# Loading the first three tiles of x from ScalarE's queue in an eight-core encoder kernel

**Trace summary.** One profiled execution on the slowest core, in us unless ns is written; L12 is line 12 of the kernel. 1 busy time (PEld: TensorE's weight loads), 2 busy tenths in 40 slices (PEclk: granted clock), 3 DMA queues, 4 the chain that ended last, 5 costly groups with the idle time before them and its releaser, 6 DMA issues.

```text
span 569.0 us, 9607 instructions; the slowest of 8 cores (566.5 to 569.0 us)
## 1 busy us (share of the span) xinstructions
PE 554.3 (97%) x3970; PEld 504.5 (89%) x3970; DVE 340.7 (60%) x614; ACT 208.1 (37%) x359; POOL 52.5 (9%) x65
## 2 busy tenths in 40 slices
PE   8999989999999999999999999999999999999996
PEld 7777967877898778799999999999999999999884
DVE  2678887889889667671455555000433155588893
ACT  3873423333441422243533333001001254454582
POOL 0000000000000000003100000111000300055550
PEclk9999999999999999999999999999999999999999
DMA  7968401121520104059999999999999889644570
GB/s 183 330 187 272 100 0 38 38 74 38 184 66 10 39 0 149 0 143 320 339 342 340 340 337 329 297 338 339 326 342 354 327 275 286 215 149 149 166 241 37
DMA packets 20715, 114.36 MB, mean 201 GB/s; under 512 B 2624, under 2 KB 4288, under 8 KB 11456
## 3 DMA queue, kind: packets, MB, share of 16 engines
q1 hardware_dynamic: 20672, 113.76, 62.2%
HBM read 109.03 MB, written 0.52 MB: 193 GB/s over the span
## 4 chain that ended last, share of the span: by engine, by line
PE 83%; DVE 8%; ACT 5%; DMA 2%; issue 1%; SPq 1%; DVEq 0%; ACTq 0%
PE PS L679 36%; PE PS L443 12%; PE PS L497 11%; PE PS L658 9%; PE PS L548 3%; PE PS L615 3%; PE PS L516 2%; DMA Xr<-x 2%; PE PS L716 2%; PE PS L718 2%; PE PS L717 2%; DVE Xr L1040 1%; DVE Kb L1106 1%; ACT XGh L804 1%; ACT Sc L847 1%
## 5 line engine op out<-in xcount | busy, mean ns | idle before, releaser
L679 PE MATMUL PS<-XG,ring 128*128 128x134 f32 (+2 forms) x1792 | 204.6, 276 | 1.3 <-issue 1.1
L679 PEld LDWEIGHTS PS<-XG,ring 128*128 128x128 f32 x1792 | 203.4, 190 | 1.9 <-issue 1.9
L1214 DVE SCALAR_TENSOR_TENSOR T<-raw,par,T 128x132 f32<-128x132 f32 (+1 forms) x176 | 68.8, 438 | 10.3 <-ACT T L937 7.6
L937 ACT ACTIVATE T<-raw,par 128x132 f32<-128x132 f32 (+1 forms) x88 | 41.8, 492 | 48.1 <-DVE raw L1202 48.1
L1202 DVE TENSOR_TENSOR raw<-PS,Rm 128x134 f32<-128x134 f32 (+1 forms) x88 | 24.5, 291 | 57.7 <-PE PS L679 43.1
L658 PE MATMUL PS<-H,ring 128*128 128x132 f32 (+1 forms) x480 | 54.7, 276 | 0.5 <-DVE XO L1183 0.5
L658 PEld LDWEIGHTS PS<-H,ring 128*128 128x128 f32 x480 | 54.2, 190 | 0.8 <-issue 0.8
L497 PE MATMUL PS<-Wvh,XGh 128*128 128x512 f32 x128 | 52.6, 411 | 0.1
L497 PE MATMUL PS<-Wvh,XGl 128*128 128x512 f32 x128 | 50.1, 391 | 0.0
L497 PE MATMUL PS<-Wvl,XGh 128*128 128x512 f32 x128 | 50.0, 391 | 0.0
L443 PE MATMUL PS<-XGh,Wkh 128*128 128x512 f32 x128 | 43.5, 401 | 1.7 <-ACT Wkh L807 1.5
(11 more groups left out here) (131 smaller groups left out, 731.9 us busy)
## 6 DMA issues: line engine op xcount, KB each, us to landing
ring<-up SPq DMA_DIRECT2D x44, 1024.0 KB, 23.2
ring<-cin SPq DMA_DIRECT2D x8, 1536.0 KB, 37.5
ring<-down SPq DMA_DIRECT2D x8, 1408.0 KB, 28.5
ring<-rows SPq DMA_DIRECT2D x22, 512.0 KB, 4.3
Wvr<-wv SPq DMA_DIRECT2D x4, 1024.0 KB, 12.9
rot<-rot SPq DMA_DIRECT2D x32, 128.0 KB, 2.3
Xr<-x SPq DMA_DIRECT2D x6, 512.0 KB, 12.2
Wkr<-wk SPq DMA_DIRECT2D x6, 512.0 KB, 3.4
```

What stands on the lines that cost most here:

```text
L679: ins = pe.matmul(bank(b)[:, 0:W - 2 * s], ring[u % SLOTS][:, c:c + P], XG[:, kt, own(s)], start=kt == 0, stop=kt == KT - 1)
L937: act.activation(T[p % 2][kind][:, 0:n - 2], raw[p % 2][kind][:, 1:n - 1], ACT.Identity, bias=ffn_col(l, p, kind, 3), scale=ffn_col(l, p, ...
L1214: dve.scalar_tensor_tensor(out=t, in0=raw[p % 2][kind][:, off:off + n - 2], scalar=ffn_col(l, p, kind, c), in1=t, op0=ALU.mult, op1=ALU.ad ...
```

**Timings so far.**

- median of 3 runs: 620.94 us (570.73 to 662.43)
- profiled execution, device time: 570.83 us
- its span, slowest core (core 6): 569.0 us
- spans of cores 0 to 7: 568.3, 566.5, 567.9, 566.6, 568.8, 566.5, 569.0, 566.7 us
- granted clock, mean by core: 0.997 to 1.000
- TensorE busy: 554.3 us (97%)
- VectorE, ScalarE, GpSimd busy: 340.7, 208.1, 52.5 us
- mean DMA rate: 201 GB/s

**Reference program.**

```
h = rms_norm(x, attn_norm_g[a])
q, k, v = jnp.split(h @ w_qkv, 3, axis=-1)
...
o = rms_norm(o, subln_g) * (1.0 - lambda_init)
x = x + o.reshape(B, S, N_HEADS * V_DIM) @ w_o
h = rms_norm(x, ffn_norm_g[i])
x = x + conv_ffn(h, ffn_w_up[i], ffn_conv_w[i], ffn_conv_b[i], ffn_w_down[i])
```

**Modification.** The three `load_x` calls for tiles 0, 1 and 2 leave SyncE's list. The same five transfers (four of 256 KB and one of 512 KB) are issued by ScalarE as the first instructions of its list, ahead of its table load. Sources, destinations, sizes and semaphores are the same. SyncE's list is now `par`, the four parts of the key weights in a row, x tiles 3 to 7, and then as before.

```
@@ sync
             sp.dma_start(par[:, 0:C_FFN], params_in[:, 0:C_FFN]).then_inc(gains_in, 16)
             load_wk_part(0, slice(0, WK_FIRST), wk_first_landed[0])
-            load_x(0)
             load_wk_part(1, slice(0, WK_FIRST), wk_first_landed[1])
-            load_x(1)
             load_wk_part(0, slice(WK_FIRST, D), wk_landed[0])
-            load_x(2)
             load_wk_part(1, slice(WK_FIRST, D), wk_landed[1])
             for kt in range(3, KT):
                 load_x(kt)
@@ scalar
+            for kt in range(3):
+                n = S // len(x_landed[kt])
+                for i, landed in enumerate(x_landed[kt]):
+                    act.dma_start(Xr[:, kt, i * n:(i + 1) * n], x_in[kt, :, i * n:(i + 1) * n]).then_inc(landed, 16)
             act.preload_act_table_set("natural_log_exp_and_others")
             act.wait_ge(gains_in, 16)
```

**Estimate beforehand.** The kernel was taken as bound by the second `Wvl`'s start on the slowest core plus 535.4 us: 33.57 + D 1.7 − G 1.3 = 34.0, span 569.4, plus 1.8 gives 571.2 us; range 569.2 to 573.1.

**Effect.** Run time stayed within half a per cent, down by 0.2%.

The changed kernel takes 570.72 us (median of 22 runs), the kernel before 571.88 (median of 22); the ratio is 0.998, interval 0.9973 to 0.9987, so it is 1.1 us faster, with 0.7 to 1.5 as the interval. The profiled execution took 570.37 us with a span of 568.5; before it was 570.83 and 569.0. A second comparison on another occasion gave 0.9979 (0.9968 to 0.9990). All of this is far inside the 2% at which a change counts here. The forecast was 571.2, in a range of 569.2 to 573.1: the time lies in the range, on the other side of the kernel before than the forecast.

What follows compares the result with a forecast made beforehand.

Steps and rivals of the forecast that it cites:

- What bounds the kernel: Whole kernel: span is the start of the second `Wvl` on the slowest core, 33.57 us, plus 535.4 us.
- SyncE's five issues fewer, ScalarE's five more: Issue lists at the start: SyncE's loss saves nothing by itself; ScalarE's 2.3 us of added issues cost 0.
- the cover: ScalarE's wait for tile 0 hides its later readiness by 1 us or more; without it the cost is 2.3 us.
- a sign of being wrong: Wrong if ScalarE's table load ends after tile 0 landed, or tile 2 lands well ahead of tile 3.
- G: Dead time at the start: first-packet waits of weights and x paid at once in two queues, landings 1.3 us earlier.
- D: Order of the bytes: tile 2 lands beside tile 3, so ScalarE's work on it comes late, costing 1.7 us.
- TensorE: TensorE's start: tile 2's product 1.1 to 1.5 us later, sum of squares 0.5 to 0.9 late, but covered, counted 0.
- the forecast's case: At TensorE, the sum of the squares, at 45.03 us before, would be 0.5 to 0.9 us late.
- the cover of TensorE's list: End of TensorE's list: its 0.5 us wait for queries and VectorE's 0.4 us delay together cover 0.9 us.
- rival A: At the start: it gains and tile 2 isn't held up, D 0.3 or less; 569.8 us; chance 0.22.
- Rival B: ScalarE's wait for tile 2: no dead time saved, G 0, tile 2 late; 572.7 us; chance 0.18.
- Rival C: Tile 2's landing: ScalarE's queue is the weaker one, D 3.5; 573.0 us, or 574.3 with G 0; chance 0.08.

Runs made afterwards that it cites:

- the touch of x: Kernel before plus one transfer: 64 bytes of each row of tile 0, 8 KB, issued first by ScalarE into an unread buffer; 571.02 us, ratio 1.000.
- one queue, tile 2 ahead of head 1's rest: Kernel before with all loads from SyncE, rest of head 0's weights before tile 1, then tile 2, rest of head 1's, tile 3; 570.88 us, 1.0006.
- tile 2 back: Changed kernel with tile 2 back in SyncE's list between the two rests of the key weights; 569.06 us, 0.9961 to the kernel before; repeated 569.09 us, 0.9968.
- the one-queue kernel with tile 3 first: Kernel before with all loads from SyncE, in the order two evenly served queues would mix them, tile 3 ahead of tile 2; 574.18 us, ratio 1.0047.

**Why the prediction was right or wrong.**

*What bounds the kernel.* Right, and the part that carried the rest. On every core of all twelve profiles the end of the span is the start of the second `Wvl` plus 535.0 to 536.0 us, over starts from 30.4 to 40.5.

*SyncE's five issues fewer, ScalarE's five more: nothing.* Right. ScalarE waits 2.10 us for tile 0 behind its table load on core 5. On cores 1, 2, 4 and 7 tile 0 landed at 3.6 to 4.2, before the load was done, so the cover was gone there. The prediction had named this as a sign of being wrong; it cost nothing, as ScalarE then waited 2.1 to 2.6 us for the first weights.

*G, 1.3 us.* The size held on the slowest core: tile 3 at 16.7 against 17.96 is 1.3. That is luck, as the reason failed. It was "a wait that the first packets of each new source pay", paid side by side in two queues. In the changed kernel the first packets of x pay none, the pause comes afterwards and holds weights and x alike, and core 4 still has its gap at zero, which was to be gone; the touch of x gained nothing (1.000). The late cores contradict it in the kernel before already: on cores 0, 2 and 6 it is the first weights that are held, from 3.0 us on, for 1.4 to 2.1 us. In its place the runs show that a second queue evens out the cores. Tile 3 landed, over the eight cores of each profile, at

| us | earliest | mean | latest |
|---|---|---|---|
| before | 15.5 | 16.6 | 18.0 |
| one queue, tile 2 ahead of head 1's rest | 14.6 | 16.1 | 17.8 |
| changed kernel | 15.4 | 16.0 | 16.8 |
| the same again | 14.5 | 15.3 | 16.8 |
| tile 2 back | 14.3 | 15.2 | 15.7 |
| the same again | 14.6 | 15.1 | 15.4 |

The spans of more executions say the same. In 49 of the kernel before, the two cores of a pair (0-1, 2-3, 4-5, 6-7) ended over 1 us apart in 167 of 196 cases; in the changed kernel in 41 of 108, with tile 2 back in 8 of 48. On most of the late cores at most 24 KB had moved by 4 us, where the changed kernel has 169 KB or more on every core of both its profiles; core 4 before is an exception, with 152 KB and a late tile 3. Why one queue leaves one core of a pair behind, these runs don't say.

*D, 1.7 us.* This is the term that was mis-sized, and it turned the sign. Tile 2 did become what the chain waits for, as the prediction put it. But ScalarE began on tile 3 at 17.50 where tile 3 had landed at 16.7, so D was 0.8. I gave ScalarE's queue a lead of 0.3 us, from the issue times; it was 1.2 at tile 2, since tile 0 ran ahead of all weights: its packets went out from 1.9 to 2.8 us on, and SyncE's queue had the 16 KB of gains, in rows of 128 bytes, until 2.7 to 4.0. A tile 2 well ahead of tile 3 was a sign of being wrong too. With D at 0.8 and G at 1.3 the sum is 33.57 + 0.8 − 1.3 = 33.1, and 33.06 was measured. Putting tile 2 back measured the term by itself, 0.6 to 1.1. Two slips of the working move no term: the rates of core 6 from 2.0 to 6.5 us sum to 801, not 862, and 2192 KB stood up to tile 2, not 2208.

*TensorE.* The zero was right, the way to it only in part. On core 5 the first key product came at 9.31, not near 8.5, as it waits for the weights; tile 2's came 0.4 later than before (16.39 against 16.02), where 1.1 to 1.5 was given, since tile 2 landed earlier than assumed; and the sum of the squares began at 44.63, 0.4 earlier instead of 0.5 to 0.9 later. Core 7 is the forecast's case, with the sum at 45.66, and its span still ends 535.5 us after `Wvl`: the cover of TensorE's list held.

*The rivals.* The measured 570.72 lies between the forecast and rival A (569.8), whose step, tile 2 not held up, is half true. It also lies within the 570.2 to 572.0 that the forecast was given, with a start of `Wvl` that moved the other way. Rival B, no dead time saved, has against it that tile 0's first half landed at 7.04 at the latest, not at 8.65 or later, and that a second queue is worth 2.2 to 2.6 us with nearly the same order. The rule of the Trainium skill (DMA: Bandwidth & Descriptors, Issuing engines are not separate DMA queues), by which only issue time is saved, would leave about the 0.9 us by which x is issued earlier; at the start of this kernel more was measured, 0.9961 against 1.0006. The measurement decides. Rival C, ScalarE's queue the weaker one, didn't happen, but it is real: issues 1.7 to 2.4 us later are enough to bring it about, at 6.5 us. The other rule of the Trainium skill (the same page, Queues, rings and completion order), turns between the queues one packet at a time, agrees with the 101 and 192 KB per us of rows of 2 and 4 KB.

**What to carry to other kernels.**

Before moving a load, find the one landing behind which the consumer's list has no more idle time; count how many bytes stand ahead of it in both queues, and how much of the consumer's work comes just before it. A second queue can help at the start of a kernel by more than the issue time that it saves, but the two are served row by row, so it reorders the landings: give it only what is needed first (tile 0 alone did as well as three tiles or better), issue it at once, and keep what is needed next in the order in which it is needed. In a kernel whose time is the slowest core's, look at the landings of all cores; here the slowest core gained 1 us and the mean of the cores hardly anything. And a forecast that lands in its range can do so with one reason wrong and one term at twice its size, as here: check the terms, not the sum.

**What the runs showed of the hardware that wasn't expected.**

- With one queue or two, transfers pause for 1 to 2 us between about 3 and 5.5 us after the start, on nearly every core. Packets of 1 and 2 KB that take 0.05 to 0.1 us otherwise take up to 2.8 us in it. It spares neither source: its first slow packets are of the weights on cores 0, 2 and 6 of the kernel before, of x on core 4, of both on the other four, and of the weights on cores 1, 2 and 4 of the changed one, where x had been moving for a microsecond. An early read of 8 KB doesn't remove it, and with the reads 1.2 to 1.4 us later it comes later (first slow packet at 4.5 to 5.7 us). Its cause is open.
- With one queue the cores fall into two groups at tile 3: 15.5 to 15.7 and 17.2 to 18.0 us before, 13.0 to 13.6 and 15.9 to 17.2 in the one-queue kernel with tile 3 first. As a rule one of each pair 0-1, 2-3, 4-5, 6-7 is late, and which one changes from execution to execution of the same program: over 49 executions of the kernel before it was core 0 in 22 and core 1 in 20.
- Two queues in use at once, with ScalarE's issues late, were served row for row (349 and 350 rows a core from 9 to 15 us), and so divided the bandwidth as 101 to 192 KB per us, with rows of 2 and of 4 KB. In the changed kernel it was 161 and 160 rows a core from 9 to 11 us.
